# Four weight low halves move from GpSimd into VectorE's threshold search, and a far key turn moves by one chunk

**Profiler page.** One profiled execution on the slowest core, in us unless ns is written; L12 is line 12 of the kernel. 1 busy time (PEld: TensorE's weight loads), 2 busy tenths in 40 slices (PEclk: granted clock), 3 DMA queues, 4 the chain that ended last, 5 costly groups with the idle time before them and its releaser, 6 DMA issues.

```text
span 209.1 us, 3382 instructions; the slowest of 8 cores (207.4 to 209.1 us)
## 1 busy us (share of the span) xinstructions
PE 191.7 (92%) x1112; PEld 167.9 (80%) x1112; DVE 165.3 (79%) x389; ACT 140.9 (67%) x297; POOL 115.0 (55%) x129
## 2 busy tenths in 40 slices
PE   0399999999999999999989899999999999999960
PEld 0299999999888998888858578889998997888740
DVE  0279999985659999999999999988977796748252
ACT  2589999176689569516918246789976889853231
POOL 2224531257945997999969965643951303951011
PEclk9999999999999999999999999999999999999997
DMA  5999997370642545694574740000472110620002
GB/s 96 218 338 256 254 277 250 84 219 4 187 118 95 141 118 157 167 196 157 159 209 131 190 119 2 0 3 0 129 213 63 51 49 3 113 89 0 3 2 100
DMA packets 14146, 25.93 MB, mean 124 GB/s; under 512 B 2608, under 2 KB 4016, under 8 KB 14128
## 3 DMA queue, kind: packets, MB, share of 16 engines
q1 hardware_dynamic: 14128, 25.71, 45.3%
HBM read 25.18 MB, written 0.52 MB: 123 GB/s over the span
## 4 chain that ended last, share of the span: by engine, by line
PE 57%; DVE 30%; issue 4%; DMA 3%; ACT 3%; SPq 1%; POOLq 0%; POOL 0%; DVEq 0%
DVE hits L1408 17%; PE psum L898 11%; PE psum L900 11%; PE psum L899 11%; PE psum L893 9%; PE psum L1116 5%; DVE cand L1442 4%; DMA xraw<-xt 3%; DVE acc L1441 3%; DVE mag L1438 3%; PE psum L1095 2%; PE psum L1096 2%; PE psum L1183 1%; PE psum L952 1%; PE psum L930 1%
## 5 line engine op out<-in xcount | busy, mean ns | idle before, releaser
L472 POOL TENSOR_TENSOR wlo<-wraw,whi 128x512 fp32r<-128x512 f32 x56 | 74.2, 1352 | 33.8 <-ACT whi L598 32.1
L898 PE MATMUL psum<-whi,uhi 128*128 128x512 f32 (+1 forms) x112 | 44.3, 395 | 1.1 <-POOL wlo L472 1.1
L899 PE MATMUL psum<-wlo,uhi 128*128 128x512 f32 (+1 forms) x112 | 42.9, 383 | 0.0
L900 PE MATMUL psum<-whi,ulo 128*128 128x512 f32 (+1 forms) x112 | 42.9, 383 | 0.0
L1408 DVE TENSOR_SCALAR_CACHE_REDUCE hits<-score,cand 128x1024 uint8<-128x1024 f32 x31 | 39.4, 1270 | 0.0
L598 ACT ACTIVATE whi<-wraw 128x512 fp32r<-128x512 f32 (+1 forms) x62 | 35.7, 621 | 0.4 <-DMA wraw<-wrest 0.4
L898 PEld LDWEIGHTS psum<-whi,uhi 128*128 128x128 f32 x112 | 21.0, 188 | 6.7 <-POOL wlo L472 3.5
L900 PEld LDWEIGHTS psum<-whi,ulo 128*128 128x128 f32 x112 | 21.0, 188 | 3.7
L899 PEld LDWEIGHTS psum<-wlo,uhi 128*128 128x128 f32 x112 | 21.1, 188 | 3.1
L522 POOL TENSOR_TENSOR flo<-fraw,fhi 128x516 fp32r<-128x516 f32 x8 | 10.5, 1310 | 19.1 <-ACT fhi L631 19.1
L1243 DVE TENSOR_TENSOR plo<-psum,phi 128x512 fp32r<-128x512 f32 x16 | 10.8, 689 | 5.3 <-PE psum L900 3.0
(11 more groups left out here) (256 smaller groups left out, 482.8 us busy)
## 6 DMA issues: line engine op xcount, KB each, us to landing
wraw<-wrest SPq DMA_DIRECT2D x56, 256.0 KB, 3.8
xraw<-xt SPq DMA_DIRECT2D x7, 512.0 KB, 8.4
fraw<-wfirst SPq DMA_DIRECT2D x8, 258.0 KB, 5.9
wraw<-wkeys SPq DMA_DIRECT2D x6, 224.0 KB, 8.9
xraw<-xt SPq DMA_DIRECT2D x2, 256.0 KB, 5.7
caus<-caus SPq DMA_DIRECT2D x1, 512.0 KB, 6.5
h<-xrows SPq DMA_DIRECT2D x1, 512.0 KB, 5.5
fgain<-fgain SPq DMA_DIRECT2D x1, 512.0 KB, 6.7
```

The lines of the kernel that those rows point to most:

```text
L472: g.tensor_tensor(split_of(c, 1)[:, k, 0:CHUNK_W[c]], raw, hi, ALU.subtract).then_inc(s_wlo, 1)
L898: te.matmul(dst, xh, wh, start=first, stop=False, **kw)
L899: te.matmul(dst, xh, wl, start=False, stop=False, **kw)
L900: return te.matmul(dst, xl, wh, start=False, stop=last, **kw)
```

**Starting point.**

- median of three runs: 210.63 us
- profiled execution: 210.96 us, span 209.1 us
- TensorE busy: 191.7 us, 92%
- VectorE busy: 165.3 us, 79%
- ScalarE busy: 140.9 us, 67%
- GpSimd busy: 115.0 us, 55%
- GpSimd's low halves, 128x512, 56 of them: 74.2 us, 1352 ns each
- VectorE's counts, 128x1024, 31 of them: 39.4 us, 1270 ns each

**Task.**

```python
def reference(x, positions, norm_in_gain, w_in, kv_norm_gain, w_uk, w_uv, idx_k_norm_gain,
              branch_norm_gain_a, branch_norm_gain_b, w_out, final_norm_gain):
    ...
        u = rmsnorm(h, norm_in_gain[layer])
        proj = u @ w_in[layer]                       # (1024 x 1024) @ (1024 x D_IN)
        qa, ka, va, za, qb, ckv, zb, iq, ik, iw = split_columns(proj)
        qa = apply_rope(qa.reshape(B, S, N_HEADS_A, HEAD_DIM), cos_h, sin_h)
        ka = apply_rope(ka.reshape(B, S, N_HEADS_A, HEAD_DIM), cos_h, sin_h)
        va = va.reshape(B, S, N_HEADS_A, HEAD_DIM)
        o_a = dilated_mixture(qa, ka, va).reshape(B, S, WIDTH_A)
        y_a = rmsnorm(o_a * jax.nn.silu(za), branch_norm_gain_a[layer])
        qb = apply_rope(qb.reshape(B, S, N_HEADS_B, HEAD_DIM), cos_h, sin_h)
        ckv = rmsnorm(ckv, kv_norm_gain[layer])
        kb = apply_rope(ckv @ w_uk[layer], cos, sin)
        iq = apply_rope(iq.reshape(B, S, IDX_HEADS, IDX_DIM), cos_h, sin_h)
        ik = apply_rope(rmsnorm(ik, idx_k_norm_gain[layer]), cos, sin)
        iw = iw * (IDX_HEADS ** -0.5 * IDX_DIM ** -0.5)
        o_lat = indexed_sparse_attention(qb, kb, ckv, iq, ik, iw)   # top 256 keys by the index score
        o_b = jnp.einsum('bshc,hcd->bshd', o_lat, w_uv[layer]).reshape(B, S, WIDTH_B)
        y_b = rmsnorm(o_b * jax.nn.silu(zb), branch_norm_gain_b[layer])
        h = h + jnp.concatenate([y_a, y_b], axis=-1) @ w_out[layer]
    return rmsnorm(h, final_norm_gain)
```

**Modification.** VectorE makes the low halves of pieces 6 and 7 of ZB and of QB: ZB's behind search step 18, QB's behind step 23. GpSimd makes only pieces 0 to 5 of the two chunks. VectorE's halves have a semaphore of their own, and the loads and matmuls that wait for a low half wait for that of the engine that makes it. In unit V 4, the far key turn of head pair 0 moves from before chunk 5 to before chunk 6.

```diff
-DUTY_AT = {9: [("clo",)], 16: [("kbT", 0), ("kbT", 1)], 19: [("strip",)], 27: [("qa",)]}
+BY_DVE = [STREAM.index(c) * STEPS + k for c in (C_ZB, C_QB) for k in (6, 7)]
+DUTY_AT = {9: [("clo",)], 16: [("kbT", 0), ("kbT", 1)], 18: [("low", n) for n in BY_DVE[0:2]], 19: [("strip",)],
+           23: [("low", n) for n in BY_DVE[2:4]], 27: [("qa",)]}
...
+        s_wlo2 = sem("w_split_by_dve")
+
+        def split_by(n):
+
+            if n in BY_DVE:
+                return s_wlo2, BY_DVE.index(n) + 1
+            return s_wlo, n + 1 - STEPS - sum(m < n for m in BY_DVE)
...
-                    sp.wait_ge(s_wlo, n - NRAW - STEPS + 1)
+                    sp.wait_ge(*split_by(n - NRAW))
...
-            lows(C_ZB)
-            lows(C_QB)
+            lows(C_ZB, 0, 6)
+            lows(C_QB, 0, 6)
...
-                            pe.wait_ge(s_wlo, (STREAM.index(c) - 1) * STEPS + k + 1)
+                            pe.wait_ge(*split_by(STREAM.index(c) * STEPS + k))
...
-            unit("V", 4, {1: query_turn, 4: lambda: near_key_turn(0), 5: lambda: far_key_turn(0)})
+            unit("V", 4, {1: query_turn, 4: lambda: near_key_turn(0), 6: lambda: far_key_turn(0)})
...
-                    pe.wait_ge(s_wlo, (STREAM.index(n) - 1) * STEPS + k + 1)
+                    pe.wait_ge(*split_by(STREAM.index(n) * STEPS + k))
...
+                elif name[0] == "low":
+                    c, k, raw, _, _ = stream(name[1])
+                    dve.wait_ge(s_whi, name[1] + 1)
+                    v.tensor_tensor(split_of(c, 1)[:, k, 0:CHUNK_W[c]], raw,
+                                    split_of(c, 0)[:, k, 0:CHUNK_W[c]].bitcast(F32), ALU.subtract).then_inc(s_wlo2, 1)
```

**Predicted.** VectorE's threshold search was taken to bound the kernel until 126 us, TensorE from there on. 210.63 + 2.75 more search - 0.70 of matmuls gave 212.7 us, with the clock risk 212.8, range 211.8 to 214.6.

**Effect.** Run time went up by 2.0%.

The changed kernel took 215.05 us (median of four runs, 213.31 to 215.75); its ratio to the kernel before is 1.0202, 95% interval 1.0166 to 1.0239, about 4.3 us. A later comparison on another chip gave 1.0227, 1.0199 to 1.0255.

A forecast was written before the change was run, and what follows sets the result against it.

The forecast's parts named there:

- The search ahead of qalo gates TensorE: At the first far key turn: its PSUM bank comes free when VectorE has made qalo, 125.94 us; TensorE starts at 125.98.
- 2.75 us more search, from 0.69 us per piece: VectorE's threshold search ahead of qalo: four added subtractions at 0.69 us each, so qalo would end near 128.7 us.
- 0.7 us less work behind the wait: At the far key turn: moving it behind one more chunk puts three matmuls of 0.23 us ahead of the wait.
- What TensorE gains from GpSimd's waits is not kept: Ahead of the far key turn: QB would end about 0.9 us sooner, but TensorE then stands waiting at the turn.
- The sum without the clock, 212.7 us: Whole kernel: 210.63 us before, plus 2.75 of longer search, less 0.70 of matmuls moved ahead of the wait.
- The clock, one chance in four, 1 to 2 us: At the far key turn: TensorE's pause may just reach a drop of its granted clock, adding 1 to 2 us.
- the likeliest time: Whole kernel: 212.8 us, the 212.7 us sum with the clock risk at one chance in four.
- the 3.9 us that the pause was to last: TensorE's wait at the far key turn for qalo, from about 124.8 to 128.7 us.
- A second gate: Behind the turn: keys, scores, masks and exponentials depend on the turn or the search's end; no size of its own.

**Why the prediction had the direction right and the size wrong.**

It foretold a slower kernel, 212.8 us in a range of 211.8 to 214.6; the kernel took 215.05. The outcome has two causes of about equal size. VectorE's four subtractions lengthen the threshold search by 2.9 us on the path that sets the end, of which about 2 us reach it, and the 3.3 us for which TensorE then stands idle bring on a spell at half its clock. With the idle time filled by unused matmuls the kernel took 212.40 us, without them 215.40, on a chip where the kernel before takes 210.57: 1.8 us for the search and 3.0 for the clock by these medians, 2.4 and 2.4 by the measured ratios (1.0114 and 1.0227).

- **The search ahead of qalo gates TensorE.** The prediction said that the first far key turn starts when VectorE has made qalo, the low half of qa, and so freed its bank, and that all behind it follows. This was right. TensorE waited 3.3 us for qalo on every core, and with the low halves back on GpSimd and only the turn moved the loss was gone: 215.29 us beside 214.96 on a slower chip, 209.71 beside 209.96 in the mean span of its cores 0 to 3.
- **2.75 us more search, from 0.69 us per piece.** It was 2.9 us. The first pair took 1.29 us, less than estimated, the second 1.78. Right within 0.15 us, but with the two sizes off in opposite ways.
- **0.7 us less work behind the wait.** From the turn's start to the end of the span it was 83.1 to 83.7 us on the eight cores before, and 82.3 to 82.7 on the cores that kept their clock after (the eight with the wait filled, three without): 0.9 us less in the mean. About right.
- **What TensorE gains from GpSimd's waits is not kept.** Right: it only made the wait at the turn longer. The gain was smaller than the 0.9 us said: measured against the search, TensorE came to the end of this work 0.7 us sooner. Four waits for GpSimd's halves, 1.1 us in all, gave way to two for VectorE's, 0.55 us at ZB and 0.42 at QB.
- **The sum without the clock, 212.7 us.** Measured with the wait filled: 212.40 us, ratio 1.0114 with an interval from 1.0068 to 1.0160. Right.
- **The clock, one chance in four, 1 to 2 us.** This is the step that failed: the term was sized too small in its chance and, on the slowest core, in its cost, and the likeliest time held only 0.1 us for it. Its danger was read from the end of the profile of one core, core 0, where TensorE stopped near 202.3 and the clock was whole until past 206. That core was among the last to lose it: on six of the eight cores of the same execution the clock fell sooner behind the last matmul than the 3.9 us that the pause was to last (on core 4, stopped near 200.3, before 204). The pause itself came out at 3.3 us; the 3.9 left out the 0.7 us of matmuls that the later turn puts ahead of it. Even so, six of eight cores lost the clock in the first profile of the changed kernel and seven of eight in the second, taken on another chip. The metric is the slowest of eight cores, so one chance in four for each core, if they fell independently, would already have made it nine in ten for the chip (1 - 0.75^8). The cost was 1.5 to 1.9 us on the six cores of the first profile, as foretold, but up to 2.8 on those of the second and 2.5 on its slowest (84.9 us behind the turn beside 82.4 on the one core that kept its clock), and the slowest core sets the time.
- **A second gate.** The prediction named the end of the search beside the turn and left it unpriced. With qalo made two steps earlier in the search TensorE's wait at the turn vanished, yet waits of 1.6 and 1.5 us came behind the search, and the kernel stayed 1.6 us over the one before (cores 0 to 3, mean span).

The Trainium skill's "TensorE: Matmul & The Clock Gate", section "What's actually happening", says that the half-rate clock, 1.2 GHz, is the default and that activity releases it to 2.4. By that rule a pause ahead of busy work is paid for after it; the trace agrees on six of eight cores in the first profile and seven in the second, where the granted clock was at its lower level behind the pause and came back to 1.00 with TensorE busy (on the slowest core of the first, the same matmul took 0.43 us at 129.47 and 0.23 at 135.13), and not on the other three, which kept 1.00.

**What to carry to other kernels.**

Work moved off an engine that is waited for briefly, onto the engine whose serial chain gates everything, lengthens that chain by nearly its full length, however small the piece: here four subtractions of 0.68 to 1.06 us brought TensorE 0.7 us ahead of the search and made the search 2.9 us longer. Ahead of moving such work, ask how long TensorE will stand idle at the new meeting point. A pause of 3.3 us in dense matmuls cost a core another 1.5 to 2.8 us in clock here, and with eight cores and the slowest counting, a risk per core becomes nearly a certainty. Read such a risk on all cores of the trace, not on one.

**What the runs showed of the hardware.**

- In the second profile of the changed kernel eight cores with the same wait of 3.3 us did not do the same: one kept the full clock, four lost about 1.5 to 1.8 us behind the turn, and the others about 2.5 to 2.8 (mean clock 0.995, 0.981 to 0.982, and 0.973 to 0.974). On the three that lost most, the clock had begun to fall while TensorE still stood idle (PEclk 0.85, 0.94 and 0.73 in a stretch without a matmul); on the four others it fell behind the turn. In seven of the eight executions of the changed kernel the slowest core was one with a mean clock of 0.974 or 0.975. The wait's length alone doesn't decide it: with the turn back before chunk 5, core 4 waited 2.6 us and lost the clock, and core 5 waited 2.8 us and kept it. The runs don't show what does.
- The same VectorE subtraction took 0.68 us in the first pair and up to 1.06 in the second. In the second pair GpSimd's rotations ran beside it and were slowed too. The timeline of GpSimd in the changed kernel, core 7, and in the kernel before, core 0, where nothing of this kind ran beside them:

```profile
116.17 0.47 POOL L497 TENSOR_TENSOR ropeB<-qraw,sind 128x128 f32<-128x128 f32 x1
116.71 0.65 POOL L499 TENSOR_TENSOR qraw<-ropeA,ropeB 128x64 f32<-128x64 f32 x1
117.32 0.76 POOL L500 TENSOR_TENSOR qraw<-ropeA,ropeB 128x64 f32<-128x64 f32 x1
```

```profile
121.02 0.32 POOL L490 TENSOR_TENSOR qraw<-ropeA,ropeB 128x64 f32<-128x64 f32 x1
121.29 0.33 POOL L491 TENSOR_TENSOR qraw<-ropeA,ropeB 128x64 f32<-128x64 f32 x1
```

Twice the time for the last two steps on GpSimd, and on VectorE 0.5 us more for the pair (1.75 on this core, 1.29 for the first pair). The step at 116.17 ran beside the first subtraction and kept its 0.47 us, while that subtraction took 1.03. The Trainium skill's "GPSIMD Engine Reference", section "1. Specifications", says that the two engines share SBUF interfaces and contend when VectorE's instruction has two SBUF inputs; these subtractions have two, and the trace agrees. No run took the rotations away to prove it.
